# First mixer of a two-block transformer kernel: a new order of steps, token factors a tile ahead, and a polynomial in PSUM

**Profiler page.** The page is one execution under the profiler, slowest core; times in us unless marked ns, Lnnn a source line. Parts: engine busy times, 40 slices in busy tenths (PEclk is TensorE's granted clock), DMA queues, the critical chain, the costliest instruction groups (busy, mean ns, idle before and its releaser), DMA issues.

```text
span 2485.2 us, 31574 instructions
## 1 busy us (share of the span) xinstructions
PE 2437.0 (98%) x13071; PEld 1976.6 (80%) x13071; DVE 1224.5 (49%) x2008; ACT 864.6 (35%) x1357; POOL 1078.5 (43%) x502
## 2 busy tenths in 40 slices
PE   8999999999999998999999999999999999999999
PEld 6778887888888877888887888887766678788887
DVE  7777667553444886553435632115465544322222
ACT  3434544122223415122223232223566742222221
POOL 4344345544444453644444554443322234544443
PEclk9999999999999998999999999999999999999999
DMA  4112223554442221554422233232211122223232
GB/s 159 52 60 79 75 70 108 172 176 156 167 136 93 94 86 60 187 179 152 152 94 94 82 107 102 93 102 77 77 60 52 60 77 93 85 94 101 93 102 85
DMA packets 72286, 257.42 MB, mean 104 GB/s; under 512 B 8144, under 2 KB 8656, under 8 KB 72144
## 3 DMA queue, kind: packets, MB, share of 16 engines
q1 hardware_dynamic: 60048, 214.98, 26.8%
q10 hardware_dynamic: 12096, 40.42, 4.5%
HBM read 253.28 MB, written 2.10 MB: 103 GB/s over the span
## 4 chain that ended last, share of the span: by engine, by line
PE 89%; DVE 8%; ACT 2%; issue 1%; ACTq 0%; POOL 0%; DVEq 0%
PE ps L528 27%; PE ps L529 27%; PE ps L530 27%; PE ps L778 2%; DVE tmpm L1473 1%; DVE arena L1473 1%; PE ps L585 1%; DVE XL L1482 1%; PE ps L570 1%; PE ps L546 1%; PE ps L940 1%; PE ps L873 1%; PE ps L930 1%; PE ps L683 1%; PE ps L919 0%
## 5 line engine op out<-in xcount | busy, mean ns | idle before, releaser
L2261 POOL TENSOR_TENSOR WL<-raw,WH 128x1024 fp32r<-128x1024 f32 x400 | 972.6, 2434 | 1137.1 <-ACT WH L980 1129.3
L528 PE MATMUL ps<-XH,WH 128*128 128x512 f32 x3144 | 1237.1, 393 | 11.5 <-DVE XL L1473 8.2
L529 PE MATMUL ps<-XL,WH 128*128 128x512 f32 x3144 | 1226.9, 390 | 0.0
L530 PE MATMUL ps<-XH,WL 128*128 128x512 f32 x3144 | 1226.6, 390 | 0.0
L528 PEld LDWEIGHTS ps<-XH,WH 128*128 128x128 f32 x3144 | 592.8, 189 | 145.7 <-issue 8.4
L530 PEld LDWEIGHTS ps<-XH,WL 128*128 128x128 f32 x3144 | 592.2, 188 | 124.3
L529 PEld LDWEIGHTS ps<-XL,WH 128*128 128x128 f32 x3144 | 592.7, 189 | 123.3 <-issue 2.2
L980 ACT ACTIVATE WH<-raw 128x1024 fp32r<-128x1024 f32 x302 | 318.3, 1057 | 725.0 <-PE ps L530 605.0
L1473 DVE SCALAR_TENSOR_TENSOR arena<-arena,ps 128x512 f32<-128x512 f32 x88 | 60.4, 687 | 514.2 <-ACT arena L1183 503.8
L2259 POOL CAST WH<-raw 128x1024 fp32r<-128x1024 f32 x98 | 106.6, 1087 | 247.9 <-PE ps L530 203.6
L1473 DVE SCALAR_TENSOR_TENSOR h<-ps,der,h 128x512 f32<-128x512 f32 (+1 forms) x106 | 77.7, 740 | 176.7 <-PE ps L530 176.7
(11 more groups left out here) (276 smaller groups left out, 1713.7 us busy)
## 6 DMA issues: line engine op xcount, KB each, us to landing
raw<-in_w SPq DMA_DIRECT2D x403, 512.0 KB, 3.4
arena<-in_w_mod ACTq DMA_DIRECT2D x72, 512.0 KB, 3.7
o_out<-h SPq DMA_DIRECT2D x8, 256.0 KB, 2.0
h<-in_x SPq DMA_DIRECT2D x4, 256.0 KB, 7.6
h<-in_x ACTq DMA_DIRECT2D x4, 256.0 KB, 6.3
raw<-in_w SPq DMA_DIRECT2D x2, 256.0 KB, 4.2
arena<-in_c ACTq DMA_DIRECT2D x1, 512.0 KB, 4.4
vec<-in_vec ACTq DMA_DIRECT2D x1, 295.5 KB, 9.4
```

The lines of the kernel that those rows point to most:

```text
L528: e.matmul(b, wh, XH[:, x, :], start=i == 0, stop=False)
L529: e.matmul(b, wh, XL[:, x, :], start=False, stop=False)
L530: p = e.matmul(b, wl, XH[:, x, :], start=False, stop=i == len(slots) - 1)
L2261: e.tensor_tensor(lo, x, hi.bitcast(F32), SUB).then_inc(*did(("split", c)))
```

**Old kernel.**

- median of 3 runs: 2487.26 us (2485.75 to 2487.89)
- the profiled execution: 2486.98 us, span 2485.2 us
- TensorE busy: 2437.0 us, 98%
- VectorE, GpSimd, ScalarE busy: 1224.5, 1078.5, 864.6 us
- mean granted TensorE clock: 0.989
- the chain that ended last: TensorE 89%, VectorE 8%, ScalarE 2%

**Task.**

```python
def mamba2_mixer(u, w_in, conv_w, conv_b, dt_bias, a_log, d_skip, gate_norm, w_out):
    zxbcdt = u @ w_in                                # 1024 -> 5152
    z, xbc, dt = jnp.split(zxbcdt, [D_INNER, D_INNER + CONV_DIM], axis=-1)
    xbc = jax.nn.silu(causal_depthwise_conv(xbc, conv_w, conv_b))
    xs, bm, cm = jnp.split(xbc, [D_INNER, D_INNER + N_GROUPS * D_STATE], axis=-1)
    dt = jax.nn.softplus(dt + dt_bias)
    a = -jnp.exp(a_log)
    y = ssd_chunked(xs * dt[..., None], dt * a, bm, cm)
    y = y + xs * d_skip[:, None]
    y = gated_group_rmsnorm(y.reshape(b, l, D_INNER), z, gate_norm)
    return y @ w_out                                 # u = rmsnorm(x, ssm_norm)
```

**Patch.** The order is written as a table of step names and reordered. For the six tiles of `FIRST` the multiplication by the token factor is a step of its own (`xb`, `xc`, `xu`), one tile ahead of the convolution, and ScalarE starts the convolution's accumulator at that step. `dt_q`, the running value of the decays' polynomial, moves from SBUF to the PSUM bank of the `dt` projection, which is released at the end of the polynomial.

```diff
+MAMBA = """
+xb0 xc0 b0 xu00 c0 dt0 xu01 u00 z00 A0 xu02 u01 z01 dec0 xu03 u02 z02 u03 B0 z03 b1 C0 c1 D0
+u10 E00 u11 E01 u12 E02 u13 E03 F0 A1 H0 b2 B1 I0
+z10 C1 z11 D1 z12 z13 E10 o00 c2 E11 o01 u20 E12 o02 u21 E13 o03 F1 u22 A2 H1 o04 o05 u23 B2 b3 I1 o06 o07
+z20 C2 z21 D2 z22 z23 E20 o10 c3 E21 o11 u30 E22 o12 u31 E23 o13 F2 u32 A3 H2 o14 o15 u33 B3 I2
+z30 C3 z31 D3 o16 z32 E30 z33 E31 o17 o20 E32 o21 o22 E33 F3 o23 H3 o24 o25 I3 o26 o27
+"""
 def mamba_order():
-    yield from (("b", 0, 0), ("c", 0, 0), ("dt", 0, 0), ("u", 0, 0), ("z", 0, 0), ("A", 0, 0), ("u", 0, 1), ("dec", 0, 0),
-                ("u", 0, 2), ("z", 0, 1), ("B", 0, 0), ("u", 0, 3), ("z", 0, 2), ("C", 0, 0), ("z", 0, 3), ("D", 0, 0),
-                ("b", 1, 0), ("E", 0, 0), ("c", 1, 0), ("E", 0, 1), ("u", 1, 0), ("E", 0, 2),
-                ("u", 1, 1), ("E", 0, 3), ("F", 0, 0), ("u", 1, 2), ("A", 1, 0), ("H", 0, 0),
-                ("u", 1, 3), ("I", 0, 0))
-    for g in (1, 2):
-        yield from (("z", g, 0), ("B", g, 0), ("z", g, 1), ("C", g, 0), ("z", g, 2), ("D", g, 0), ("z", g, 3),
-                    ("E", g, 0), ("o", g - 1, 0), ("b", g + 1, 0), ("E", g, 1), ("o", g - 1, 1),
...
-                ("E", 3, 3), ("F", 3, 0), ("o", 2, 4), ("o", 2, 5), ("H", 3, 0), ("o", 2, 6), ("I", 3, 0), ("o", 2, 7))
+    for step in MAMBA.split():
...
+                    if what in ("xu", "xb", "xc"):
                         m = conv_tile((what, g, i))
                         round_weights("u", m)
                         conv(m, done)
                         done += 1
+                    elif what in ("u", "b", "c"):
...
+                        due.append((m, tmp[conv_list.index(m) % 2]))
...
-                d.then_inc(*did(("free", "dt", 0)))
+                d.then_inc(*did())
...
                 def decays():
+                    dt_q = ps("dt", 0)[:, 0:P]
...
-                    STT(dt_dt, dt_q, 2.0, dt_dt, MUL, ADD).then_inc(*did())
+                    STT(dt_dt, dt_q, 2.0, dt_dt, MUL, ADD).then_inc(*did(("free", "dt", 0)))
...
+                def factor(m):
+                    w.wait_ge(*at("sum", "u", m))
+                    TT(ps("u", m), ps("u", m), r, MUL).then_inc(*did(("xp", m)))
                 def conv(m, n):
                     x, acc = ps("u", m), tmp[n % 2]
-                    w.wait_ge(*at("sum", "u", m))
-                    TT(x, x, r, MUL).then_inc(*did(("xp", m)))
+                    if m not in FIRST:
+                        factor(m)
                     gates()
...
+                    if what in ("xu", "xb", "xc"):
+                        factor(conv_tile((what, g, i)))
```

More of the change, by code:

```diff
@@ L99 @@
 FIRST = (16, 20, 0, 1, 2, 3)
-def mamba_order():
-    yield from (("b", 0, 0), ("c", 0, 0), ("dt", 0, 0), ("u", 0, 0), ("z", 0, 0), ("A", 0, 0), ("u", 0, 1), ("dec", 0, 0),
[4 rows of a table removed]
-    for g in (1, 2):
-        yield from (("z", g, 0), ("B", g, 0), ("z", g, 1), ("C", g, 0), ("z", g, 2), ("D", g, 0), ("z", g, 3),
-                    ("E", g, 0), ("o", g - 1, 0), ("b", g + 1, 0), ("E", g, 1), ("o", g - 1, 1),
[L114 to L120, removed]
-                ("E", 3, 3), ("F", 3, 0), ("o", 2, 4), ("o", 2, 5), ("H", 3, 0), ("o", 2, 6), ("I", 3, 0), ("o", 2, 7))
+MAMBA = """
[5 more added lines that the diff above has]
+"""
+def mamba_order():
+    for step in MAMBA.split():
+        what = step.rstrip("0123456789")
+        n = step[len(what):]
+        yield what, int(n[0]), int(n[1:] or 0)
 def conv_tile(step):
     what, g, i = step
-    return {"u": 4 * g + i, "b": 16 + g, "c": 20 + g}[what]
+    return {"u": 4 * g + i, "b": 16 + g, "c": 20 + g}[what[-1]]
 def mixer_order():
@@ L318, in build @@
         place[0], a1 = a0, place[0]
-        dt_v, dt_u, dt_s, dt_s2, dt_q, dt_dt, dt_dg = (alloc(P) for _ in range(7))
+        dt_v, dt_u, dt_s, dt_s2, dt_dt, dt_dg = (alloc(P) for _ in range(6))
         place[0] = a1
@@ L1061, in conv @@
                     A(acc, ps("u", m), ACT.Identity, bias=cols(hcb, m), scale=cols(hcw, 72 + m)).then_inc(*did(("ca", m)))
-                    due.append((m, acc))
                 def gate():
@@ L1098, in mamba @@
                         gate()
-                    if what in ("u", "b", "c"):
+                    if what in ("xu", "xb", "xc"):
                         m = conv_tile((what, g, i))
@@ L1103, in mamba @@
                         done += 1
+                    elif what in ("u", "b", "c"):
+                        m = conv_tile((what, g, i))
+                        if m not in FIRST:
+                            round_weights("u", m)
+                            conv(m, done)
+                            done += 1
+                        due.append((m, tmp[conv_list.index(m) % 2]))
                     elif what == "z":
@@ L1688, in mamba @@
                     par = g % 2
-                    if what not in ("u", "b", "c", "z", "E", "o", "D"):
+                    if what not in ("u", "b", "c", "z", "E", "o", "D", "xu", "xb", "xc"):
                         gates()
-                    if what in ("u", "b", "c"):
+                    if what in ("xu", "xb", "xc"):
+                        factor(conv_tile((what, g, i)))
+                    elif what in ("u", "b", "c"):
                         conv(conv_tile((what, g, i)), done)
```

**Predicted.** TensorE was taken as the whole kernel's floor, so only its idle or half-speed time in the first mixer, about 28 us, could be won. Half of that, 14 us, gave 2473 us, between 2463 and 2482.

**After the run.** About level: a run takes 0.2% less time than it did.

| | before | changed |
|---|---|---|
| median | 2486.59 us (12 runs) | 2480.06 us (12 runs) |
| ratio | | 0.998, 95% interval 0.9973 to 0.9988 |
| profiled execution | 2486.98 us, span 2485.2 us | 2479.52 us, span 2477.4 us |
| TensorE busy | 2437.0 us | 2428.7 us |
| mean granted clock | 0.989 | 0.992 |

The kernel became 6.5 us faster; 14 had been forecast. The changed kernel's runs lie in groups that differ by the mean clock: eight at 2479.5 to 2480.7 us (0.992 to 0.993), one at 2483.2, three at 2486.1 to 2486.3 (0.990), level with the kernel before; the profile is one of the eight.

What follows compares the result with a forecast made beforehand.

Steps and rivals of the forecast that it cites:

- E10: Step of the first mixer, first output of group 1: the order sets another projection before it; no size of its own.
- E30: Step of the first mixer, first output of the last group; the prediction doesn't name it and gives no size.
- E31: Step of the first mixer, output of the last group after E30; the prediction doesn't name it and gives no size.
- What can be won: First mixer, 50 to 420 us: TensorE's idle time and clock below 1 hold about 28 us in all.
- VectorE's chain ahead of E00: 34 to 100 us: about five waits for ScalarE go, 4 us; PSUM operands save 4 to 5 us of polynomial.
- The order ahead of E00: z01 ahead of dec0, whose second matmul waited 3.9 us for a bank; two projections more between states and E00.
- E01: Output step of group 0 in the first mixer: 2 us of loss allowed from here through E03.
- E03: Output step of group 0 in the first mixer, end of the stretch from E01 that was allowed 2 us.
- half of the 28: Left over: 3 us before E00, 2 through E01 to E03, 2 to 3 at H0, 3 at D1; gain 14 us.
- The tail: Behind H3 and I3, where the split into halves stops TensorE: more output tiles; no size of its own given.
- The other side: dt's bank held longer, work ahead of tokens, waits at H0, B1, D1 cost 15 us over gains: 2495 us; slower 0.04.

**Why the prediction had the direction right and the size wrong.**

In the order's names the first digit is the group of heads: E00 and E10 are the first outputs of groups 0 and 1, E30 and E31 those of the last group, H the sums for the gated norm, I the norm, C and D the states, z11 and z12 two gate tiles of group 1, z31 and z32 two of group 3. A gate tile is a projection for TensorE.

Main cause of the small gain: TensorE's waits moved instead of going away. From 50 to 420 us it was idle for 18.0 us before and 18.0 us after; only the time lost to half speed fell, from 10.2 to 4.8 us. Up to E00 the change had won 13.6 us, in start and in work done. Of these 7.9 us were lost before E10, mostly because the new order had used up the independent projections ahead of H0: TensorE waited 5.12 us for VectorE's sums, and VectorE then 6.74 us for TensorE's next projection. With that projection moved in front of H0, one swap in the order, E10 started at 168.86 us instead of 174.65, 5.8 us earlier.

At the end of the mixer only 1.4 us of this swap were left, and the kernel took 2478.66 us against 2480.06. The rest went in the last group, which had lost 3.8 us in the changed kernel too: behind idle gaps of 2.05 and 2.91 us at z31 and z32 TensorE ran at half speed for 3.4 and 5.7 us, where behind the same gaps in the changed kernel's profile it ran at full speed. So the swap shows what H0 cost up to E10, and not that the missing 7.5 us would come back without H0's wait.

- **What can be won.** The prediction counted 28 us of idle and half-speed TensorE in the mixer. The rows add up to that (18.0 and 10.2 us), and no kernel here came near it: the best median was 2478.66 us, some 8 us below the kernel before.
- **VectorE's chain ahead of E00.** It said that early token factors take away about five waits of 0.85 us for ScalarE, and PSUM operands 4 to 5 us of the polynomial. VectorE's rows bear both out: of six waits at the first convolutions, 5.1 us in all, one of 0.25 us is left, and nine polynomial steps fell from 5.50 + 2.51 to 2.63 + 0.29 us, 5.1 less. But the polynomial's 5 us were worth little: with it back in SBUF, E00 started at 98.58 us against 97.72 and the profiled run took 2479.86 us against 2479.52, as VectorE with its shorter polynomial waited 2.94 and 1.23 us for the first two gate tiles.
- **The order ahead of E00.** It said that the wait of 3.9 us for a PSUM bank at the decays' transposes would go and that two more projections would cover the states. Right: the wait is gone, 1.65 us of idle time are left at E00 where 3 were allowed, none through E01 to E03 where 2 were. This needs both halves of the change: in work done by E00, the order alone won 5.5 us, early factors and PSUM polynomial alone 3.3, all together 13.6. In the kernel's time the order's share doesn't show: early factors and PSUM polynomial with the old order came to a ratio of 0.9979 (0.9969 to 0.9988), the whole change to 0.998 (0.9973 to 0.9988); the medians are 2483.07 and 2480.06 us, the means 2481.8 us for each.
- **The step that failed: what would be left, "half of the 28".** It allowed 2 to 3 us at H0 and 3 at D1. Measured were 5.12 at H0, none at D1, and 3.92 and 2.03 us for PSUM banks at z11 and z12, with 4.8 us lost to half speed from 100 to 180 us (0.06 x 80). It had no wait in the last group beyond what was there; there were 2.04 and 2.90 us at z31 and z32, against 1.69 us at E30 before. In all 22.8 us of 28.2 are left by the same stretches (18.0 idle, 4.8 half speed), where 14 were forecast; that makes a gain of 5.4 us, near the 6.5 measured.
- **Why banks.** z11 and z31 waited for the bank of the norm's factors, which VectorE reads last in I; z12 and z32 for the bank of the gate tile before, which VectorE frees only behind the chain of states and heads. With the last group's gate tiles put back ahead of the states these waits went, but waits of 2.36 and 2.22 us came at E30 and E31, this time with half speed behind them (3.4 us lost), and the kernel took 2483.57 us. How much a well-placed order wins there stays open.
- **The tail.** More output tiles behind H3 and I3 were to cover the split into halves. Right: the 2.3 us of waits there went, with the half speed behind them (1.8 us), and 4.8 us were won behind E30.
- **The other side,** new waits at H0, B1 and D1 that would bring the kernel to 2495 us, did not happen for the whole change; but the order without the other two parts came out level, 2489.28 us, ratio 1.0008 (0.9999 to 1.0018).

Filling TensorE's gap further brought nothing more: with two projections around H0 instead of one, TensorE's waits at H0 and at the norm went, yet the time was 2478.88 us against 2478.66. VectorE then had one convolution more ahead of z11, TensorE waited 4.22 us there for a bank, with half speed behind it, and E10 started at 175.45 us.

**What to carry to other kernels.**

When two engines that each follow one order feed each other, moving independent work ahead of one dependency takes it from the next: count the filler left at every later wait, and add up work done, not only the start of a step, when orders are compared. A shorter chain pays only up to the next wait for the other engine. Add up the idle time of all stretches before and after: a wait that is gone at one step may stand at another. After filling a gap, look at which engine then works without waiting, for its work sets what comes next. And where runs of one kernel fall into levels, compare the levels and not the medians alone.

**What the runs showed of the hardware.**

- **The polynomial beside GpSimd.** Of the nine VectorE steps of 128x128 with both operands in SBUF, six took 0.29 us, one 1.07, one 2.44 and one 2.51 us; the three long ones run beside GpSimd operations of 1.04, 2.39 and 2.40 us. With one operand in PSUM none of the nine took over 0.30 us, though a GpSimd operation of 2.39 us ran beside them. The Trainium skill, page "SBUF — State Buffer", section "SBUF: two separate sides", says that a VectorE operation with two SBUF inputs and a GpSimd operation that reads SBUF exclude each other from a shared port pair for a whole instruction. The trace agrees in the three lengths.
- **The same idle gap, two clocks.** An idle gap of 2.90 us was followed by matmuls at the full clock in the changed kernel (0.39 us records, 2.4 GHz), and one of 2.91 us at the same step by half speed, 1.2 GHz, for 5.7 us (346.7 to 352.4, 0.63 us records) in the kernel with one projection moved ahead of H0. There a gap of 2.05 us was followed by half speed too, for 3.4 us; these two gaps took back all but 1.4 of 5.8 us won. That the runs of one kernel fall into groups about 6 us apart, with mean clocks of 0.992 to 0.993 and 0.990, fits this, but no profile of the upper group was taken, so it isn't shown. The Trainium skill, page "TensorE: Matmul & The Clock Gate", Part 1, calls the window in which activity is judged free-running, not tied to the kernel's start; the two traces don't contradict that, and don't show it either.
